# One chunk of a 31-tap convolution, split between TensorE and VectorE

### Which function is being tuned?

```python
def parallel_mixer(h, ...):
    z = h @ w_in
    a = a_val * sigmoid(a_gate)
    a = dwconv_centred(a, conv_dw, conv_dw_b)   # 31 taps, 512 channels
    a = silu(layernorm(a, conv_ln_g, conv_ln_b))
    q, k = apply_axial_rope(rmsnorm(q)), apply_axial_rope(rmsnorm(k))
    att = gqa_blocked(q, k, v)                  # softmax over 512 keys
    return concat([a, att]) @ w_out
```

### What does the change do?

TensorE does taps 0 to 19 of chunk 2, all in the first nine steps, and ScalarE makes 20 diagonal matrices in place of 31. VectorE adds the bias to TensorE's bank and then adds taps 20 to 30 there, the last one writing `ay`; ScalarE's copy with the bias is gone. VectorE's 38 fills of this stage (26, the bias and 11) are spread evenly over the 32 tiles of scores, one or two at each.

```diff
-PE_TAPS = (3, 3, 3, 3, 3, 3, 2, 2, 2, 1, 1, 1, 2, 1, 1)
+PE_TAPS = (3, 3, 2, 2, 2, 2, 2, 2, 2)
+PE_K = sum(PE_TAPS)
...
-                    pe.wait_ge(taps_made, K2)
+                    pe.wait_ge(taps_made, PE_K)
...
-                    ins = pe.matmul(t.ap[:], tap_of(k), av[:, DVE_CC, k:k + T], start=k == 0, stop=k == K2 - 1)
-                if k == K2 - 1:
+                    ins = pe.matmul(t.ap[:], tap_of(k), av[:, DVE_CC, k:k + T], start=k == 0, stop=k == PE_K - 1)
+                if k == PE_K - 1:
                     ins.then_inc(t.full, 1)
...
-            for k in range(K2):
+            for k in range(PE_K):
                 w = V_CDW + CC * k + DVE_CC
                 st.done(act.activation(tap_of(k), ident[:], ACT.Copy, scale=vec[:, w:w + 1]), taps_made)
...
-                    if n == len(PE_TAPS) - 1:
-                        t = Tile(T0["conv31_pe"])
-                        t.wait_full(act)
-                        st.done(act.activation(ay[:, DVE_CC], t.ap[:], ACT.Identity,
-                                               bias=vec[:, V_CB + DVE_CC:V_CB + DVE_CC + 1]), tile=t)
+                    pass
...
+                t = Tile(T0["conv31_pe"])
+                t.wait_full(v)
+                ts(t.ap[:], t.ap[:], col(V_CB + DVE_CC), None, ALU.add)
+                yield
+                for k in range(PE_K, K2):
+                    last = k == K2 - 1
+                    stt(ay[:, DVE_CC] if last else t.ap[:], av[:, DVE_CC, k:k + T], col(V_CDW + CC * k + DVE_CC), t.ap[:],
+                        ALU.mult, ALU.add, tile=t if last else None)
+                    yield
...
-            per_tile = -(-(DVE_CC * K2 - sum(TAPS_BEFORE_ROPE) - TAPS_BEHIND_K) // (H1 * NT))
+            left = DVE_CC * K2 + 1 + K2 - PE_K - sum(TAPS_BEFORE_ROPE) - TAPS_BEHIND_K
+
+            def taps_at(i):
+                return left * (i + 1) // (H1 * NT) - left * i // (H1 * NT)
...
-                        fill(per_tile)
+                        fill(taps_at(i))
```

### What did one profiled run look like?

How to read it: one execution, slowest core, us unless ns; L and a number is a source line. 1 busy time by engine, 2 the same in 40 slices (tenths; PEclk the granted TensorE clock), 3 DMA queues, 4 the chain that set the end, 5 groups by cost and what they waited for, 6 DMA issues and landing times.

```text
span 1528.8 us, 18608 instructions
## 1 busy us (share of the span) xinstructions
PE 1473.9 (96%) x7119; PEld 1197.0 (78%) x7119; DVE 722.4 (47%) x1063; ACT 407.9 (27%) x829; POOL 865.0 (57%) x333
## 2 busy tenths in 40 slices
PE   3999999999999999999999999999998999999997
PEld 3788777778888888888898834789688888888886
DVE  6898146553741112112244986350527544454446
ACT  3101034332520111102243376451514211111113
POOL 1757453445755656565568995375054765656551
PEclk8899999999999999999999999999999999999999
DMA  8775221232333232323243200233022322222231
GB/s 335 290 258 210 97 83 59 80 108 86 111 97 110 84 110 84 109 85 108 86 142 109 84 1 1 82 112 111 4 85 82 107 90 102 92 100 94 98 99 67
DMA packets 91912, 162.45 MB, mean 106 GB/s; under 512 B 3469, under 2 KB 44353, under 8 KB 91841
## 3 DMA queue, kind: packets, MB, share of 16 engines
q1 hardware_dynamic: 88720, 155.20, 29.6%
q10 hardware_dynamic: 3121, 6.26, 1.3%
HBM read 159.35 MB, written 2.10 MB: 106 GB/s over the span
## 4 chain that ended last, share of the span: by engine, by line
PE 84%; DVE 9%; ACT 3%; issue 1%; DMA 1%; POOL 0%; SPq 0%; DVEq 0%; ACTq 0%; POOLq 0%
PE bank L703 26%; PE bank L704 26%; PE bank L705 26%; DVE bank L1686 2%; DVE smx L2052 1%; PE bank L1111 1%; DVE ada_acc L1686 1%; DVE x L1682 1%; DVE bank L1682 1%; DMA ada_w<-in_w_ada 1%; PE bank L1181 1%; PE bank L1162 1%; PE bank L955 1%; PE bank L978 1%; ACT junk L1274 1%
## 5 line engine op out<-in xcount | busy, mean ns | idle before, releaser
L620 POOL TENSOR_TENSOR w_lo<-w_raw,w_hi 128x2048 fp32r<-128x2048 f32 x119 | 553.4, 4650 | 9.9
L618 POOL TENSOR_SCALAR w_hi<-w_raw 128x2048 fp32r<-128x2048 f32 x119 | 231.0, 1941 | 573.7 <-DMA w_raw<-in_w_in 116.5
L703 PE MATMUL bank<-ht_hi,w_hi 128*128 128x512 f32 (+1 forms) x1200 | 444.6, 371 | 0.8 <-DVE ht_lo L1682 0.8
L704 PE MATMUL bank<-ht_hi,w_lo 128*128 128x512 f32 (+1 forms) x1200 | 441.6, 368 | 0.0
L705 PE MATMUL bank<-ht_lo,w_hi 128*128 128x512 f32 (+1 forms) x1200 | 441.5, 368 | 0.0
L703 PEld LDWEIGHTS bank<-ht_hi,w_hi 128*128 128x128 f32 x1200 | 227.8, 190 | 42.2 <-DVE ht_lo L1682 2.7
L705 PEld LDWEIGHTS bank<-ht_lo,w_hi 128*128 128x128 f32 x1200 | 227.7, 190 | 37.4
L704 PEld LDWEIGHTS bank<-ht_hi,w_lo 128*128 128x128 f32 x1200 | 227.8, 190 | 36.7 <-issue 0.5
L1686 DVE SCALAR_TENSOR_TENSOR uc<-bank,par,uc 128x511 f32<-128x511 f32 x88 | 66.0, 750 | 168.0 <-ACT uc L1652 166.5
L1682 DVE TENSOR_TENSOR facc<-bank,facc 128x512 f32<-128x512 f32 x104 | 71.9, 692 | 118.4 <-PE bank L705 110.6
L1652 ACT ACTIVATE uc<-bank,par 128x512 f32<-128x512 f32 x44 | 34.4, 781 | 259.0 <-PE bank L705 256.3
(11 more groups left out here) (258 smaller groups left out, 2013.1 us busy)
## 6 DMA issues: line engine op xcount, KB each, us to landing
w_raw<-in_w_in SPq DMA_DIRECT2D x27, 1024.0 KB, 5.0
ada_w<-in_w_ada SPq DMA_DIRECT2D x48, 512.0 KB, 7.1
w_raw<-in_w_up SPq DMA_DIRECT2D x22, 1024.0 KB, 4.9
w_raw<-in_w_mlp_in SPq DMA_DIRECT2D x16, 1024.0 KB, 5.2
w_raw<-in_w_mlp_out SPq DMA_DIRECT2D x16, 1024.0 KB, 4.9
w_raw<-in_w_down SPq DMA_DIRECT2D x11, 1024.0 KB, 4.9
w_raw<-in_w_out SPq DMA_DIRECT2D x8, 1024.0 KB, 5.0
w_raw<-in_w_mem_kv SPq DMA_DIRECT2D x8, 1024.0 KB, 5.2
```

The costliest lines, as they stand in the source:

```text
L618: g.tensor_scalar(w_hi[:, r], w_raw[:, r], 1.0, 1.0, ALU.mult, ALU.mult).then_inc(slab_hi, 1)
L620: g.tensor_tensor(w_lo[:, r], w_raw[:, r], w_hi[:, r].bitcast(F32), ALU.subtract).then_inc(slab_split, 1)
L703: inc_free(pe.matmul(o, ah, bh, start=start, stop=False))
L704: pe.matmul(o, al, bh, start=False, stop=False)
```

### How fast was the old version?

| what | value |
|---|---|
| median of three runs | 1531.63 us |
| profiled execution, its own time | 1530.55 us |
| its span | 1528.8 us |
| PE busy | 1473.9 us (96%) |
| DVE busy | 722.4 us (47%) |
| ACT busy | 407.9 us (27%) |
| POOL busy | 865.0 us (57%) |
| chain that ended last | PE 84%, DVE 9%, ACT 3% |
| attention stage changed, 878.6 to 912 us | DVE 27.88 busy of 33.40 |
| same stage, 932 to 948 us | PE 14.54 and DVE 11.47 busy of 16.00 |

### What was expected?

TensorE was taken to bound most of the kernel, VectorE this stage. VectorE's added operations delay the norm's sums by 11.1 us, less some tenths for TensorE's lighter load: about 10.5 us slower, 1542.0 us, range 1537.5 to 1546.0 us.

### Faster or slower?

Change in run time: +0.97%.

The changed kernel takes 1545.28 us, the median of four runs (1542.84 to 1547.59), against 1531.28 us for the kernel before, a ratio of 1.0097 with a 95% interval of 1.0084 to 1.0110: 14.0 us slower. A ratio here can differ a little from the quotient of the two medians beside it, which is 1.0091 for these two. The profiled execution took 1546.17 us and its span is 1544.4 us, 15.6 us more than the span of before.

What follows compares the result with a forecast made beforehand.

Steps and rivals of the forecast that it cites:

- VectorE, not TensorE, bounds the stage: First half of the stage: the chain runs maximum, tap, maximum on VectorE, 2.10 us a tile; TensorE's saving hardly shows.
- Where the added operations show: Tiles 0 to 15: 2.6 us; 18 to 23: 0.9 us; 26 to 31: eight fills at 0.86 us; others hidden.
- an added tap costs 0.86 us where VectorE is full: VectorE's tap in a score tile, from its start at 882.80 to the next maximum at 883.66: 0.86 us.
- TensorE's lighter load gives back some tenths: Waits ended by TensorE's lighter load take some tenths off 11.1 us, leaving about 10.5 us.
- the norm's sums would wait for VectorE's last tap and push the rest of the attention back: End of the stage: last tap ends near 958.9; the sums, at 947.77 before, and the attention behind move 11.1 us later.
- the products keep their durations: TensorE's products with the values and norm's sums: unstated assumption; the forecast's sum holds no term for them taking longer.
- The way to a faster kernel: TensorE paces the steps, VectorE's gaps take the extra taps: eleven taps at 0.86 to 1.05 us off, near 1521 us; chance 0.05.

### Why was the prediction right in its direction and too low in its time?

The main cause of the 14.0 us is VectorE, which set the pace of this stage before and got twelve more operations in it: 10.4 of the 16.0 us by which the stage grew in the trace (the attention of the second block from its first scores to the end of the norm's sums, 72.84 us before and 88.86 after). With those operations alone, TensorE keeping all its 31 taps, the kernel took 1544.73 us against 1531.68. With TensorE's lighter load alone, the eleven taps left out, it took 1531.46 us. The second cause is TensorE's granted clock, which was 1.00 through the stage before and 0.87 after: the other 5.6 us.

- That VectorE, not TensorE, bounds the stage: right. The forecast read this from a chain of maximum, tap, maximum, 2.10 us a tile. Eleven taps off TensorE are worth 0.6 to 0.9 us there at the full clock, and nothing in the measured time.
- Where the added operations show: right. The forecast had three of the twelve in the first 16 of the 32 tiles of scores, one in tiles 18 to 23 and eight in the last six, while the fills of the four tiles between hide behind waits for the products with the values. It priced these parts at 2.6, 0.9 and 7.6 us, 11.1 us in all; measured at the full clock were 2.3, 0.9 and 7.2 us, 10.4 us in all.
- That an added tap costs 0.86 us where VectorE is full: too high. The forecast took it from the start of a tap to the start of the next maximum, but a tile of 2.10 us with a tap and one of 1.34 us without, both in the trace of before, are only 0.76 us apart. In the changed kernel a tile with one fill took 2.13 us and one with two 2.92 us: 0.79 us for each.
- That TensorE's lighter load gives back some tenths, which made 11.1 us into 10.5: this did not happen. With all 31 taps kept on TensorE and the same twelve operations added, the three parts took 2.3, 0.8 and 7.2 us, 10.3 us in all. That 10.5 us stands so near the 10.4 us measured is luck: a price too high and a gain that did not come cancelled.
- That the norm's sums would wait for VectorE's last tap and push the rest of the attention back: right. They start 0.24 us behind it, and of what follows only 0.8 us changed.
- That the products keep their durations: this step failed, and it is the one that left the forecast too low. The sum priced every group of TensorE as in the trace of before and had no term for a clock that falls once TensorE waits more. In the stage of the changed kernel two groups of products with the values, 3.65 us each before, took 5.16 and 6.30 us, and the norm's sums took 5.11 us for 3.70 us, at a granted clock of 0.57 and 0.58 in those stretches: 5.6 us on the chain, and 4.1 us in a second trace. With useless products put into TensorE's idle time these groups took 3.65, 3.58 and 3.67 us; the median fell from 1545.28 to 1542.10 us and the ratio to the kernel before from 1.0097 to 1.0056.
- The time: 1542.0 us was forecast with a range of 1537.5 to 1546.0 us, and the median was 1545.28 us. Set on the 1531.63 us of before, the ratio of 1.0097 gives 1546.5 us, just above the range. Of slowing, 10.5 us were forecast against 14.0 us between the medians; the missing term, 4.1 to 5.6 us in the traces, is of the size of that gap.
- The way to a faster kernel, that TensorE paces the steps and the time falls to 1521 us, did not occur; the run with the lighter TensorE alone rules it out.

The Trainium skill, in "TensorE: Matmul & The Clock Gate", Part 1, says that the lower clock is the default and that activity releases it, with 1.2 and 2.4 GHz as its two states. The traces agree: the granted clock fell to 0.57 in stretches behind less busy ones (15.75 of 20.00 us where it had been 18.61), and was back at 1.00 in the stretch behind each long group.

What remains open: which of the groups meets the lower clock. In the five traces of a kernel with a changed load it was all three, the second and third, the second, the first and third, and none.

### What carries over to other kernels?

Work moved off the engine that is busiest over the whole span can bring nothing in a stage that another engine paces: read from that stage's chain who has room (TensorE was recorded busy 33.40 of 33.40 us in the first half of this stage, and its load still did not set the time), and price the moved work on the receiver, here 0.79 us an operation. Take that price from a tile with the operation and a tile without it, not from the start of the operation to the start of the next. Where the change makes TensorE wait more, add a term for its clock: each group on the chain behind the new waits may take longer, here up to 1.7 times as long. And look at what waits for the last of the added operations; here seven of the ten microseconds arose in the last six tiles ahead of a sum that everything else stood behind.

### What did the runs show of the hardware that was not expected?

- TensorE's clock fell by VectorE's load alone. With all 31 taps still on TensorE and twelve operations more on VectorE, the first product group took 5.35 us for 3.65 us at a granted clock of 0.60; with TensorE's work lighter and VectorE's unchanged, a group took 5.35 us too.
- Unneeded products paid for themselves: 21 of them, some 19 us of TensorE's time, shortened the stage by 4.2 us against the changed kernel's first trace and by 2.7 us against its second.
- The stage, less what its long groups took over their full-clock time, repeats closely: 83.3, 83.3 and 83.2 us in three traces with the added operations, 72.84 and 72.83 us in two without.
